# Expert weights loaded by transfers of 1 MB, two slots of the ring at a time

**Profile.** One profiled execution on the slowest core, in us unless ns is written; L12 is line 12 of the kernel. 1 busy time (PEld: TensorE's weight loads), 2 busy tenths in 40 slices (PEclk: granted clock), 3 DMA queues, 4 the chain that ended last, 5 costly groups with the idle time before them and its releaser, 6 DMA issues.

```text
span 1969.4 us, 30756 instructions
## 1 busy us (share of the span) xinstructions
PE 1891.4 (96%) x11337; PEld 1663.4 (84%) x11337; DVE 1351.9 (69%) x1584; ACT 1128.3 (57%) x1445; POOL 162.8 (8%) x162
## 2 busy tenths in 40 slices
PE   7999999999999878999999999999999999999993
PEld 6888888889676667999989999989999989999992
DVE  6754354553445327888777898777898777888775
ACT  7542333443566325666566676566676576666563
POOL 1000000000000001011101011101011101111102
PEclk8999999999999889999999999999999999999997
DMA  5323322434000116989889999899899899898986
GB/s 194 107 82 101 117 78 67 134 107 149 1 1 1 65 45 236 312 306 306 288 303 317 312 304 309 288 310 321 307 308 306 298 309 322 308 307 304 305 303 230
DMA packets 242992, 431.79 MB, mean 219 GB/s; under 512 B 13728, under 2 KB 64976, under 8 KB 242832
## 3 DMA queue, kind: packets, MB, share of 16 engines
q1 hardware_dynamic: 237216, 415.22, 62.3%
q0 software_dynamic: 4544, 15.21, 2.1%
q10 hardware_dynamic: 1136, 0.06, 0.0%
HBM read 421.78 MB, written 12.78 MB: 221 GB/s over the span
## 4 chain that ended last, share of the span: by engine, by line
PE 92%; DVE 3%; DMA 2%; ACT 2%; issue 1%; SPq 0%; POOL 0%; POOLq 0%; DVEq 0%; ACTq 0%
PE psum L1816 24%; PE psum L1817 9%; PE psum L344 8%; PE psum L345 8%; PE psum L346 8%; PE psum L1835 8%; PE psum L1837 8%; PE psum L1836 8%; PE psum L1669 2%; PE psum L1636 1%; PE psum L1810 1%; PE psum L1597 1%; PE psum L1599 1%; PE psum L1598 1%; PE psum L1717 1%
## 5 line engine op out<-in xcount | busy, mean ns | idle before, releaser
L1192 DVE TENSOR_TENSOR mw_lo<-mw_raw,mw_hi 128x1024 fp32r<-128x1024 f32 x675 | 846.3, 1290 | 129.9 <-ACT mw_hi L813 123.9
L813 ACT ACTIVATE mw_hi<-mw_raw 128x1024 fp32r<-128x1024 f32 x675 | 691.5, 1055 | 216.3 <-DMA mw_raw<-in_moe_out_dram 116.8
L1816 PE MATMUL psum<-x_sel,mw_hi 128*128 128x288 f32 x1792 | 446.5, 340 | 4.2 <-DVE mw_lo L1192 3.1
L1817 PE MATMUL psum<-x_sel,mw_lo 128*128 128x144 f32 x1792 | 412.4, 230 | 0.0
L1816 PEld LDWEIGHTS psum<-x_sel,mw_hi 128*128 128x128 f32 x1792 | 338.0, 189 | 9.4 <-DVE mw_lo L1192 3.3
L1817 PEld LDWEIGHTS psum<-x_sel,mw_lo 128*128 128x128 f32 x1792 | 343.6, 192 | 2.3
L1816 PE MATMUL psum<-hid,mw_hi 128*128 128x288 f32 x896 | 229.1, 345 | 0.0
L1817 PE MATMUL psum<-hid,mw_lo 128*128 128x144 f32 x896 | 207.4, 231 | 0.0
L344 PE MATMUL psum<-hT_hi,w_hi 128*128 128x512 f32 x496 | 195.3, 394 | 4.2 <-DVE hT_lo L1033 2.4
L345 PE MATMUL psum<-hT_lo,w_hi 128*128 128x512 f32 x496 | 193.8, 391 | 0.0
L346 PE MATMUL psum<-hT_hi,w_lo 128*128 128x512 f32 x496 | 193.6, 390 | 0.0
(11 more groups left out here) (281 smaller groups left out, 2528.0 us busy)
## 6 DMA issues: line engine op xcount, KB each, us to landing
mw_raw<-in_moe_in_dram SPq DMA_DIRECT2D x448, 512.0 KB, 5.0
mw_raw<-in_moe_out_dram SPq DMA_DIRECT2D x224, 512.0 KB, 5.9
raw<-in_ffn_in_dram SPq DMA_DIRECT2D x22, 1024.0 KB, 5.0
raw<-in_w_kv_dram SPq DMA_DIRECT2D x8, 1024.0 KB, 5.3
raw<-in_ffn_out_dram SPq DMA_DIRECT2D x8, 768.0 KB, 4.2
raw<-in_ffn_out_dram SPq DMA_DIRECT2D x8, 640.0 KB, 4.1
raw<-in_w_q_dram SPq DMA_DIRECT2D x4, 1024.0 KB, 4.9
raw<-in_w_o_dram SPq DMA_DIRECT2D x4, 1024.0 KB, 5.8
```

The source lines that it names most:

```text
L813: act.activation(mw_hi[:, off % MR, :], mw_raw[:, off % MR, :], ACT.Copy).then_inc(m_hi, 1)
L1192: dve.tensor_tensor(mw_lo[:, off % MR, :], mw_raw[:, off % MR, :], mw_hi[:, off % MR, :].bitcast(F32), ALU.subtract).then_inc(m_lo, 1)
L1816: pe.matmul(both, whi, x, start=start_, stop=False, skip_group_check=True)
L1817: return pe.matmul(o[:, 0:NW], wlo, x[:, 0, :], start=False, stop=stop_, skip_group_check=True)
```

**Starting point.**

| what | value |
|---|---|
| median of 3 runs | 1972.89 us (1968.55 to 1978.49) |
| profiled execution, its own time | 1970.99 us |
| span in its profile | 1969.4 us |
| mean granted TensorE clock | 0.979 |
| TensorE busy | 1891.4 us (96%) |
| VectorE busy | 1351.9 us (69%) |
| ScalarE busy | 1128.3 us (57%) |
| traffic | 431.79 MB, of it 672 expert loads of 512 KB |

**Task.**

```python
D_MODEL, SEQ, TOP_K, N_EXPERTS, D_FF_EXPERT = 1024, 512, 2, 8, 3584
# layer 0: multi-scale pooling, dense SwiGLU; then one shared K/V
# layer 1: stick-breaking attention, then the mixture of experts:
def moe_swiglu(h, w_router, w_in, w_out):
    logits = hf.astype(jnp.float32) @ w_router.astype(jnp.float32)
    top_v, top_e = lax.top_k(logits, TOP_K)
    gates = jax.nn.softmax(top_v, axis=-1)
    ...                                    # tokens sorted by expert
    def expert_block(args):
        xb, e = args
        g, u = jnp.split(xb @ w_in[e], 2, axis=-1)   # w_in[e]: 1024 x 7168
        return (jax.nn.silu(g) * u) @ w_out[e]       # w_out[e]: 3584 x 1024
    ...                                    # rows times gate, added per token
return rmsnorm(x, g_final)
```

**Change tried.** Each transfer of expert weights now fills two neighbouring slots of the ring. `m_load` waits until both are free, writes both, and counts on the semaphore of the even one; the high split of either slot waits for that semaphore. The source slices take four blocks of 128 rows where they took two. The filler loads become one of two slots and one of one slot. Splits, matmuls, the ring's eight slots and the hand-back of each slot stay as they were.

```diff
-            def m_load(K, off, src):
-
-                sp.wait_ge(m_used, MR * K + off + 1)
-                dst = mw_raw[:, off % MR, :].rearrange("p (a n) -> p a n", a=2)
-                sp.dma_start(dst, src).then_inc(m_landed[off % MR], 16)
+            def m_load(K, off, src, slots=2):
+
+                r = off % MR
+                sp.wait_ge(m_used, MR * K + off + slots)
+                dst = mw_raw[:, r:r + slots, :].rearrange("p s (a n) -> p (s a) n", a=2)
+                sp.dma_start(dst, src).then_inc(m_landed[r], 16)
...
-                return w[:, 2 * hs:2 * hs + 2, bass.ds(CH * i + u * FE, CH)]
+                return w[:, 4 * hs:4 * hs + 4, bass.ds(CH * i + u * FE, CH)]
...
-                return w[:, 2 * jj:2 * jj + 2, h * CH:(h + 1) * CH]
+                return w[:, 4 * jj:4 * jj + 4, h * CH:(h + 1) * CH]
...
-                    for n in range(16):
-                        m_load(2 * i + pair_place(t), n, in_half(ew if n % 8 < 4 else eb, i, n // 8, n % 4))
+                    for n in range(8):
+                        m_load(2 * i + pair_place(t), 2 * n, in_half(ew if n % 4 < 2 else eb, i, n // 4, n % 2))
...
-                            for d in range(2):
-                                m_load(pair_place(t), n, out_half(e, h, 2 * j + d))
-                                n += 1
+                            m_load(pair_place(t), n, out_half(e, h, j))
+                            n += 2
...
-            for n in range(MAHEAD):
-                m_load(extra_place(n_extra), n, ffn_in[0, 0:2 * P, 0:CH].rearrange("(a p) n -> p a n", p=P))
+            for n in range(0, MAHEAD, 2):
+                m = min(2, MAHEAD - n)
+                m_load(extra_place(n_extra), n, ffn_in[0, 0:2 * m * P, 0:CH].rearrange("(a p) n -> p a n", p=P), m)
...
-                act.wait_ge(m_landed[off % MR], 16 * (K + off // MR + 1))
+                act.wait_ge(m_landed[off % MR // 2 * 2], 16 * (K + off // MR + 1))
```

More of the change, by code:

```diff
@@ L480, in _ @@
                     with sp.Fori(0, BLOCKS) as i:
-                        for n in range(8):
-                            m_load(extra_place(t) + i, n, in_half(e, i, n // 4, n % 4))
+                        for n in range(4):
+                            m_load(extra_place(t) + i, 2 * n, in_half(e, i, n // 2, n % 2))
                     n = 8 * BLOCKS
                     for h in range(2):
-                        for jj in range(2 * BLOCKS):
+                        for jj in range(BLOCKS):
                             m_load(extra_place(t), n, out_half(e, h, jj))
-                            n += 1
-                    for k in range(4):
-                        m_load(extra_place(t), n + k, ffn_in[0, 0:2 * P, 0:CH].rearrange("(a p) n -> p a n", p=P))
-            for n in range(MAHEAD):
-                m_load(extra_place(n_extra), n, ffn_in[0, 0:2 * P, 0:CH].rearrange("(a p) n -> p a n", p=P))
+                            n += 2
+                    for k in range(2):
+                        m_load(extra_place(t), n + 2 * k, ffn_in[0, 0:4 * P, 0:CH].rearrange("(a p) n -> p a n", p=P))
+            for n in range(0, MAHEAD, 2):
+                m = min(2, MAHEAD - n)
+                m_load(extra_place(n_extra), n, ffn_in[0, 0:2 * m * P, 0:CH].rearrange("(a p) n -> p a n", p=P), m)
             sp.wait_ge(x_t, DT * n_extra + DT * (NPAIR + 1))
```

**After the run.** The edit cost 0.65% of the run time.

The changed kernel takes 1985.62 us (median of 6 runs, 1983.21 to 1989.86), the kernel before 1972.89 us (1968.55 to 1978.49). The ratio is 1.0065, with a 95% interval of 1.0048 to 1.0081: 12.7 us slower by the medians. The profiled execution has a span of 1981.5 us at a mean granted clock of 0.978 (before 1969.4 us, 0.979). The longer time lies in the expert stage and its start.

A forecast was written before the change was run, and what follows sets the result against it. The prediction took TensorE to bound the expert stage; stalls of 0 to 3 us, about 1.5 us at the start and 0 to 1 us at the end were summed as +2 to +5 us, giving 1976 us, range 1966 to 1998.

The forecast's parts named there:

- no change that can be told: Whole kernel: a sum of +2 to +5 us, time within 0.5% of before, given 0.65.
- The sum behind the forecast: Whole kernel: late-pair stalls, start and end together add +2 to +5 us.
- Bound by TensorE, so larger transfers win nothing: Expert stage from 840 us: TensorE waits less than 2 us for split slots, so fewer or larger transfers win nothing.
- Landing estimated at 6.5 to 7 us: Expert stage: a pair's first slot, issued about 10.6 us ahead, counts as landed after 6.5 to 7 us.
- the 1.3 to 1.8 us forecast: Expert stage: slack left for a pair's first slot after landing and 2.3 us of splits; about 4.7 us before.
- Stalls of 0 to 3 us in the likely case: Expert stage: some late pairs show as short TensorE stalls, 0 to 3 us in all; the mean slack holds.
- The start: Start of the expert loads: the third slot lands with the fourth before the first x tiles, about 1.5 us more.
- The end: End of the kernel: fillers stay 1.5 MB as before, costing 0 to 1 us.
- The rival, that the queue's delay grows with pairs,: Expert stage: wide slots late in many blocks, about 30 us, 2005 us; slower by over 0.5% had 0.30.

**Why the prediction was right in its range and wrong in its likeliest case.**

The prediction was 1976 us, "no change that can be told" with 65%, and a range to 1998 us. The kernel took 1985.6 us, 0.65% more, which was given 30%. The sum behind the forecast was put at +2 to +5 us (its terms add up to 1.5 to 5.5) and the measured loss is 12.7 us; that the time lies in the range is owed to the range's width and not to the sum.

**The main cause.** The change takes away the slack that let the kernel before sit out bursts of other traffic on the DMA engines. A pair is asked for one slot later and no part of it counts until all of it is in. Once in the output stage of each pair of experts the queues also carry gathers of token rows (1.11 MB), and twice stores of rows (0.56 MB each); landings there take 7 to 10 us instead of 5, and TensorE runs dry. With this row traffic all but left out, the kernel with pairs takes 1.0019 of before (1.0006 to 1.0031), where it took 1.0065; the kernel with single loads does not gain by the same cut (0.9998, 0.9987 to 1.0009). So some 9 of the 12.7 us are owed to stalls behind row traffic: (1.0065 - 1.0019) x 1972.9 = 9.1 us, by the two intervals 5 to 13 us.

**Bound by TensorE, so larger transfers win nothing: right.** Nothing came back anywhere. Nor is the size what hurts: with two transfers of 512 KB for each pair of slots, issued together and waited for together, the kernel took 1991.2 us, 1.0085 of before. The Trainium skill, "DMA: Bandwidth & Descriptors", section "Rules for kernel authors", advises at least 1 MiB per DMA for most bandwidth. In this trace that bought a median landing of 5.0 us for 1 MB against 5.4 us for half of it, and no time, as the splits, and not the engine that sets the pace, waited for it.

**Landing estimated at 6.5 to 7 us: wrong, too long.** The prediction took the rate from the queue's mean share (316.47 MB in 1060 us at 87.9%, 340 GB/s) and added 1.5 us to the 5.4 us of a single slot. Measured, the engines move 399 to 421 GB/s in bursts, and the median pair lands in 5.0 us. By the prediction's own terms the average slack was therefore 10.6 - 5.0 - 2.3 = 3.3 us, larger than the 1.3 to 1.8 us forecast.

**Stalls of 0 to 3 us in the likely case: the step that failed.** The prediction took the longest landing of 9.9 us as a rare value of a spread. It is not one: in the kernel before, slots 467 to 475 all land 7.7 to 9.9 us after their issue, and the like happens once in each pair of experts, where rows are gathered. In a cluster each late pair follows another, with none between in which to catch up. From the ninth slot's first matmul to the last matmul the changed kernel took 1172.4 us, the kernel before 1164.0: 8.4 us. Of these 6.0 us stand as gaps in TensorE's rows, and 1.7 us are clock: in that stretch TensorE was granted 0.50 for 13.7 us in all, and for 10.2 us before. The prediction had no term for the clock.

**Of the two parts, the whole landing weighs more.** With two transfers of 512 KB issued together when both slots are free, each waited for by itself, the kernel took 1976.6 us, 1.0010. With the loads issued one by one as before and each even slot waiting for its partner too, it took 1982.0 us, 1.0041, of which 2 to 3 us are the start. With both, it took 1.0085. The likely reason is that the first slot of a pair is asked for first and could have been split while the second half was under way; a measure of that alone was not taken.

**The start: +1.5 us forecast, +2.6 us by the trace.** Counted from the first load's issue, the first tile of the experts' input tokens (an x tile) was kept 1.8 us later (10.2 against 8.5 us) as the third slot now lands with the fourth. That was forecast. Then the clock adds to it: TensorE, idle longer at 735 to 742 us, was granted 0.83 of the clock from 742 to 752 us (0.50 for 3.4 us of it), where it had 1.00 before, and eight tiles took 1.7 us more. So the first expert matmul came 3.5 us later (25.5 against 22.0 us). Part of that was given back in the first block, where TensorE was granted 0.50 for 3.4 us and before for 6.8 us: at the first matmul on the ninth slot 2.6 us were left (43.8 against 41.3 us). With the first eight slots of the changed kernel loaded singly, that point came 3.3 us sooner (40.6 us), but the times did not follow: 1988.2 us, 1.0078. What the start is worth is thus shown by the traces, and fits the 0.2% that stay without row traffic, but no time of that run shows it.

**The end: 0 to 1 us forecast, 0.7 us in these two traces**, from the last expert matmul to the end of the span (34.4 against 33.7 us). With the same two filler loads, but the first eight slots loaded singly, it was 33.6 us, so the difference may be chance.

**The rival, that the queue's delay grows with pairs,** put 0.3 us on a third of all 336 pairs and came to about 30 us and 2005 us (34 us and 2006 us by its own figures), beyond the range that the prediction itself gave. The delay did not grow (5.0 us in the median); TensorE waited at eight places, up to 1.7 us each. The side was right, the mechanism only in part.

What stays open: which of gathers and stores does more, as both were cut together. By where they stand in the changed kernel's trace, 3.4 us of the waits follow gathers (at 989, 1288 and 1883 us) and 2.8 us follow stores (from 1074 to 1090, at 1371 and 1667 us). Open too is why the times of one kernel differ by 7 to 16 us between executions.

**What to carry to other kernels.**

The slack of a ring is not judged by the mean landing but by the landings at the worst recurring place; list the slots that landed late and see whether they stand together and beside which other traffic. Joining two transfers makes the first half wait for the second and the issue wait for the second slot; where the consumer is the bound, that spends slack and buys nothing. If loads are to be issued two at a time all the same, two transfers with a landing of their own to wait for held the loss to 0.1% here.

**What the runs showed of the hardware.**

**A short stall can cost twice its length.** TensorE's clock fell with the longer stalls in the middle of a busy stage. Windows of the changed kernel and of the kernel before (stretch, us, busy of TensorE, its weight loads, VectorE, ScalarE and GpSimd, then granted clock, DMA share, GB/s):

```profile
985.00:989.20 4.20, 2.49 (x22) 2.35 (x20) 1.38 (x2) 2.01 (x2) 0.00 (x0) 1.00 1.05 388
989.20:992.60 3.40, 3.40 (x8) 2.72 (x9) 3.05 (x3) 2.46 (x3) 0.00 (x0) 0.50 1.04 384
```

```profile
985.00:989.20 4.20, 4.20 (x25) 3.41 (x23) 3.71 (x4) 3.24 (x4) 0.00 (x0) 1.00 1.06 392
989.20:992.60 3.40, 3.40 (x29) 3.23 (x27) 3.27 (x5) 3.21 (x5) 0.00 (x0) 1.00 1.03 378
```

Behind the stall of 1.7 us the engine runs at 0.50, which is 1.2 GHz, for 3.4 us, and loses another 1.7 us. In the kernel with two transfers of 512 KB issued and waited for together, 3.4 us at 0.50 came with stalls of 2.5, 1.7 and 1.8 us at 1285, 1586 and 1886 us, and none with one of 1.5 us at 1671 us. With single loads whose even slot waits for its partner, one stall of 4.2 us came with 6.8 us at half clock:

```profile
1872.00:1876.60 4.60, 1.39 (x12) 1.22 (x10) 0.35 (x1) 1.44 (x2) 0.00 (x0) 1.00 1.04 386
1876.60:1883.40 6.80, 5.78 (x14) 4.20 (x14) 5.59 (x5) 3.62 (x4) 0.00 (x0) 0.50 0.62 217
```

The clock also falls where TensorE's rows show no idle time. In the kernel before it was granted 0.50 for 6.8 us from 965 us on, right behind 24 matmuls of one column each (a row of its timeline, then windows):

```profile
962.75 3.09 PE L1797 MATMUL psum<-tok_of,pick 128*128 128x1 f32 x24
...
961.60:965.00 3.40, 3.40 (x27) 3.18 (x26) 3.38 (x3) 2.10 (x3) 0.00 (x0) 1.00 0.95 294
965.00:968.40 3.40, 3.40 (x17) 3.40 (x17) 2.31 (x3) 1.52 (x3) 0.00 (x0) 0.50 0.73 280
```

So the mean clock of a kernel does not tell what its stalls cost; the falls have to be looked at one by one. The Trainium skill, "TensorE: Matmul & The Clock Gate", section "What's actually happening", says that a gate lets the array run at 1.2 or at 2.4 GHz by how busy it has been recently. The traces here agree: their clock records hold only 0.50 and 1.00.

**Another queue's traffic delays a transfer.** While the gathers moved 1.11 MB in 15 us (20.7% of the engines), pairs landed in 8.4 us; with 0.20 MB (4.8%) in the same stretch they landed in 6.3 us. In the 15 us on either side, in which the other queue moved nothing, the changed kernel's pairs landed in 5.0 and 4.9 us. The Trainium skill, "DMA: Bandwidth & Descriptors", section "Queues, rings and completion order", says that each engine takes turns between the queues that have work. The trace agrees in so far as both queues moved data in the same stretch and the weights' landings grew; the turns themselves are in no row.
